# Second norm and router inside the projection's block, rows kept in chunk order, overflow lists built in the seventh expert

### What is the reference?

```python
def _hier_moe(x, w_group, b_group, w_expert, b_expert, w13, w2):
    pg = softmax(xf @ w_group + b_group)            # 4 groups, the best one is taken
    g = argmax(pg); wg = pg[g]
    le = (xf @ w_expert + b_expert).reshape(n_tok, 4, 8)[g]
    tv, ti = top_k(le, 2)                           # 2 of its 8 experts
    we = softmax(tv) * wg
    eid = g * 8 + ti
    ...
    hb = xf[toks] @ w13[e]                          # 1024 -> 1024
    y  = (silu(hb[:, :512]) * hb[:, 512:]) @ w2[e]  # 512 -> 1024
    return sum over the 2 experts of we * y
# h = h + mixer(rms(h, norm1)); h = h + _hier_moe(rms(h, norm2), ...); y = rms(h, norm_f)
```

### What does the change do?

The norm and the router become a class, `NormRoute`, whose instructions are issued inside the block of the projection. Each tile is squared and scaled as soon as its h is ready. The scaled rows are stored with the columns of one chunk side by side. The router's weights are padded to 64 columns, the two halves of the chunks go to two halves of the array, and a folding matmul adds them. The overflow lists (`list_more`) are built on VectorE in the seventh expert; the first quads use `near`, which needs the ranks alone. The hidden rows are stored in the order in which they are turned. The overflow loop stands inside an `If`. Loads of the last ring slots are issued at the end of the projection's matmuls. Clearing blocks are replaced by clears on GpSimd inside the next block.

```diff
-def out_proj_phase(k, mix, wo, behind):
+def out_proj_phase(k, mix, wo, behind, last_units, place, route):
...
-        acc = k.ps(ctx, "op_acc", [P, TILES, 2, 512])
+        acc = k.ps(ctx, "op_acc", [P, 5, 512])
+        small = k.ps(ctx, "op_small", [P, 512])
+        nr = NormRoute(k, ctx, 0, place, route, pt, small)
...
+                nr.load(sp)
                 behind(sp)
+                sp.wait_ge(done, 3)
+                last_units(sp)
...
             def _(dve):
+                nr.own = Own(dve, nr.own_s)
                 for t in range(2):
                     dve.wait_ge(done, t + 1)
...
+                    nr.invert(dve, t, t + 1)
+                    nr.scale(dve, t + 1, t)
...
+                nr.leave_v(dve, 0)
+                nr.invert(dve, 2, 3)
+                nr.scale(dve, 3, 2)
+                nr.leave_v(dve, 1)
+                nr.leave_v(dve, 2)
+                nr.choose(dve)
...
+class NormRoute:
+    def scale(self, dve, n, t):
...
+        def columns(a):
+            return a.rearrange("p (n c) -> p c n", c=KC)
...
+        self.k.nc.vector.scalar_tensor_tensor(out=self.xn[0:r, t, :].rearrange("p (c n) -> p c n", c=KC),
+                                              in0=columns(self.k.h[0:r, t, :]), scalar=self.rstd[0:r, t:t + 1],
+                                              in1=columns(self.gain[0:r, :]), op0=ALU.mult, op1=ALU.mult).then_inc(self.normed, 1)
...
+        def products(tiles, lo, hi):
+            pe.wait_ge(self.left_a, tiles)
+            pe.wait_ge(self.left_v, tiles)
+            for c in range(4):
+                for half in range(2):
+                    last = T.matmul(small[64 * half:64 * half + 64, lo:hi], self.w[:, 4 * half + c, :],
+                                    self.xT[:, 4 * half + c, lo:hi], start=c == 0, stop=c == 3)
+            last.then_inc(self.logits_t, 1)
...
+        turn(0)
+        turn(1)
+        pe.wait_ge(self.loaded, 96)
+        products(2, 0, 256)
+        turn(2)
+        folds(1, (0, 1))
+        products(3, 256, NTOK)
+        folds(2, (2,)).then_inc(self.logits, 1)
...
+        own.inc(V.tensor_scalar(self.over[:], rank[:], SLOT - 0.5, FAR, ALU.is_ge, ALU.mult))
+        own.do(V.scalar_tensor_tensor(out=route["near"][:], in0=ef[:], scalar=float(SLOT), in1=rank[:], op0=ALU.mult, op1=ALU.add))
+        own.inc(V.tensor_tensor(route["near"][:], route["near"][:], self.over[:], ALU.add))
...
 def experts_phase(k, li, route, ring, place):
-                    last = nc.tensor.matmul(hps[64 * q:64 * q + 64, j * SLOT:(j + 1) * SLOT], hid[strip, j:WIDE:4],
+                    last = nc.tensor.matmul(hps[64 * q:64 * q + 64, j * SLOT:(j + 1) * SLOT], hid[strip, 64 * j:64 * j + 64],
...
-                    last = nc.tensor.matmul(xps[:].rearrange("p a b -> p (a b)")[:, c * n:(c + 1) * n], xn[0:r, t, c:D:KC],
+                    last = nc.tensor.matmul(xps[:].rearrange("p a b -> p (a b)")[:, c * n:(c + 1) * n], xn[0:r, t, c * P:(c + 1) * P],
...
         def more(eng, body):
+            eng.wait_ge(listed, 1)
             total = eng.value_load(route["total"][:], min_val=0, max_val=MORE)
-            with eng.Fori(0, MORE_ROUNDS) as i:
-                with eng.If(MORE_ROUND * i < total):
...
+            with eng.If(0 < total):
+                with eng.Fori(0, MORE_ROUNDS) as i:
+                    with eng.If(MORE_ROUND * i < total):
...
                         own.inc(V.tensor_tensor(pick[b][:, t, 0:n], one[0][:, t, 0:n], one[1][:, t, 0:n], ALU.add))
+                    own.sync()
+                    dve.sem_inc(picked, 1)
+                    for t in range(TILES):
                         own.inc(V.tensor_scalar(part[:, t, 0:n], one[0][:, t, 0:n], route["weight"][:, t, 0:1], None, ALU.mult))
...
-                    V.tensor_tensor(hid[HI, :], gu[b % 2][HI, 0:WIDE], act_g[HI, :], ALU.mult).then_inc(hidden, 1)
+                    V.tensor_tensor(by_turn(hid[HI, :]), columns(gu[b % 2][HI, 0:WIDE]), columns(act_g[HI, :]), ALU.mult).then_inc(hidden, 1)
...
+                    if b == QUAD + 2:
+                        list_more()
...
-def glu_phase(k, zT, glu, rest, behind):
+def glu_phase(k, zT, glu, rest, behind, freed, place, route):
-        acc = k.ps(ctx, "glu_ps", [P, 4, 2, 512])
+        acc = k.ps(ctx, "glu_ps", [P, 2, 2, 512])
...
             out_proj_phase(k, mix, wo, early)
-            k.clear()
-            moe_layer(k, 0, routes[0], ring, place, RING - 3)
-        k.clear()
+            out_proj_phase(k, mix, wo, early, late, place, route)
+            experts_phase(k, 0, route, ring, place)
```

More of the change, by code:

```diff
@@ L40 @@
 SLOT = 32
+PAD = 8
+NL = PAD + NE
+MOST = NTOK // SLOT
+FAR = 4096.0
 MORE = (2 * NTOK - 1) // (SLOT + 1)
@@ L184, in _, with clear_within @@
                     pool.sem_clear(range(lo, hi + 1))
+    def clear_within(self, pool):
+        for n in self.dirty:
+            pool.sem_clear(range(n, n + 1))
+        self.dirty = []
     def sem(self, name):
@@ L1059, in product @@
                     for half in range(2):
-                        out = acc[64 * half:64 * half + 64, 2, 0, :] if t == 2 else acc[:, t, half, :]
+                        out = acc[64 * half:64 * half + 64, 4, :] if t == 2 else acc[:, 2 * t + half, :]
                         last = nc.tensor.matmul(out, mixT[:, c, P * t:P * t + ROWS[t]],
@@ L1102, in _, with sb @@
                     h = k.h[0:NS, 2, half * 512:(half + 1) * 512]
-                    nc.vector.tensor_tensor(h, acc[64 * half:64 * half + 64, 2, 0, :], h, ALU.add)
+                    nr.own.inc(nc.vector.tensor_tensor(h, acc[64 * half:64 * half + 64, 4, :], h, ALU.add))
+                nr.own.sync()
+                dve.sem_inc(nr.h_ready, 1)
+                nr.leave_v(dve, 0)
[4 more added lines that the diff above has]
+                nr.choose(dve)
 def moe_route(k, ctx, li):
+    def sb(name, shape, dt=F32):
+        return k.sb(ctx, f"{name}{li}", shape, dt)
     return {
[L1109 to L1114, removed]
+        "near": sb("near", [P, TILES, 2]), "dest": sb("dest", [P, TILES, 2]), "weight": sb("weight", [P, TILES, 2]),
+        "experts": sb("experts", [1, 64], I32), "total": sb("total", [1, 1], I32),
+        "lane": sb("lane", [P, P]), "quad": sb("quad", [P, QUADS]), "limits": sb("limits", [P, MOST]),
+        "oh": sb("oh", [P, TILES, 2, NE]), "rank": sb("rank", [P, TILES, 2]), "ef": sb("ef", [P, TILES, 2]),
+        "cnt": sb("cnt", [P, NE]),
     }
@@ L1149, in __init__ @@
         self.mix = self.all[:, 0:TILES * MIX_W].rearrange("p (t d) -> p t d", t=TILES)
[L1152 to L1176, removed]
@@ new lines, in __init__ @@
+        self.gain = sb("gain", [P, D])
+        self.w, self.bias, self.before = sb("wr", [P, KC, 64]), sb("br", [P, NL]), sb("before", [P, P])
+        self.fold, self.ones, self.count_up = sb("fold", [P, NL]), sb("ones", [P, P]), sb("count_up", [P, NE])
+        self.ss, self.ms, self.rstd = sb("ss", [P, 4]), sb("ms", [P, 4]), sb("rstd", [P, 4])
+        self.lT, self.lg = sb("lT", [P, TILES * P]), sb("lg", [P, TILES, NL])
+        self.gmax, self.gidx = sb("gmax", [P, TILES, 8]), sb("gidx", [P, TILES, 8], U32)
@@ new lines, in __init__ @@
+        self.sel = self.gain[:, 0:TILES * 2 * NE].rearrange("p (t j e) -> p t j e", t=TILES, j=2)
+        names = ("made cleared blank loaded gained h_ready squared inverted rooted warm normed turned left_a left_v "
+                 "logits_t logits_c logits shifted exps delta chosen counted own")
+        (self.made, self.cleared, self.blank, self.loaded, self.gained, self.h_ready, self.squared, self.inverted, self.rooted,
+         self.warm, self.normed, self.turned, self.left_a, self.left_v, self.logits_t, self.logits_c, self.logits, self.shifted,
+         self.exps, self.delta, self.chosen, self.counted, self.own_s) = (k.sem(f"r{li}_{n}") for n in names.split())
@@ new lines, in __init__, with load @@
+        self.own = None
+    def load(self, sp):
+        li, k = self.li, self.k
+        sp.dma_start(self.gain[:], k.i["norm2"][li].partition_broadcast(P)).then_inc(self.gained, 16)
+        sp.wait_ge(self.blank, 2)
+        for dst, src in ((self.w[:, :, 0:GROUPS], k.i["moe_w_group"][li].rearrange("(p c) n -> p c n", c=KC)),
+                         (self.w[:, :, PAD:NL], k.i["moe_w_expert"][li].rearrange("(p c) n -> p c n", c=KC)),
+                         (self.bias[:, 0:GROUPS], k.i["moe_b_group"][li].partition_broadcast(P)),
+                         (self.bias[:, PAD:], k.i["moe_b_expert"][li].partition_broadcast(P)),
+                         (self.before[:], k.c["before"]), (self.fold[:], k.c["fold"])):
+            sp.dma_start(dst, src).then_inc(self.loaded, 16)
@@ new lines, in tables @@
+    def tables(self, pool):
+        G, route = self.k.nc.gpsimd, self.route
+        G.memset(self.w[:], 0.0).then_inc(self.blank, 1)
+        G.memset(self.bias[:], NEG).then_inc(self.blank, 1)
+        G.memset(self.lT[:], 0.0).then_inc(self.cleared, 1)
```

(77 more changed lines are left out.)

388 lines of the change are left out of this document (207 added, 181 removed).

### What does the profiler show before the change?

How to read it: one execution, slowest core, us unless ns; L and a number is a source line. 1 busy time by engine, 2 the same in 40 slices (tenths; PEclk the granted TensorE clock), 3 DMA queues, 4 the chain that set the end, 5 groups by cost and what they waited for, 6 DMA issues and landing times. The chain is left out here.

```text
span 1684.6 us, 26396 instructions
## 1 busy us (share of the span) xinstructions
PE 1376.3 (82%) x11415; PEld 853.2 (51%) x11415; DVE 559.9 (33%) x1374; ACT 233.1 (14%) x481; POOL 76.9 (5%) x88
## 2 busy tenths in 40 slices
PE   7999887957999999899745457995699989998873
PEld 4556663344655555556325346544465546554531
DVE  1025554042122212221228998124312231222112
ACT  1011112010000100011114133202010010001101
POOL 0100101000000000000002900000000000000000
PEclk9999878965778877877865578896677887788886
DMA  7422554742799999999932002635289999999992
GB/s 232 150 75 75 165 161 154 314 168 119 325 427 426 427 428 426 427 427 426 427 116 57 0 1 101 234 148 218 83 355 428 427 426 427 428 427 427 426 426 112
DMA packets 70142, 465.18 MB, mean 276 GB/s; under 512 B 14940, under 2 KB 32604, under 8 KB 44764
## 3 DMA queue, kind: packets, MB, share of 16 engines
q1 hardware_dynamic: 67572, 461.53, 67.2%
q10 hardware_dynamic: 2448, 1.87, 0.4%
HBM read 456.66 MB, written 6.72 MB: 275 GB/s over the span
## 5 line engine op out<-in xcount | busy, mean ns | idle before, releaser
L1434 PE MATMUL xps<-pick_e,token_rows 128*128 128x128 f32 (+1 forms) x768 | 254.7, 483 | 30.0 <-DVEq L1646 16.9
L1434 PEld LDWEIGHTS xps<-pick_e,token_rows 128*128 128x128 f32 (+1 forms) x768 | 201.7, 327 | 85.6 <-issue 42.5
L1410 PE MATMUL gu<-ring,xgT_e 128*32 128x256 f32 x3456 | 217.5, 406 | 23.8 <-DMA ring<-in_moe_w 22.2
L1410 PEld LDWEIGHTS gu<-ring,xgT_e 128*32 128x32 f32 x3456 | 117.8, 118 | 115.8 <-issue 29.0
L1426 PE MATMUL yps<-ring,hidT_e 128*32 128x256 f32 x1376 | 121.2, 512 | 21.3 <-DVE hidT_e L1659 19.4
L454 PE MATMUL z_ps<-win_ring,xT 128*128 128x384 f32 x384 | 127.5, 488 | 0.8 <-PEq L224 0.8
L1418 PE MATMUL hps<-ident,hid_e 32*64 32x32 f32 x1024 | 73.5, 287 | 34.5 <-DVE hid_e L1653 34.5
L1418 PEld LDWEIGHTS hps<-ident,hid_e 32*64 32x64 f32 x1024 | 66.1, 209 | 67.5 <-DVE hid_e L1653 53.0
L1653 DVE TENSOR_TENSOR hid_e<-gu,act_g_e 64x256 f32<-64x256 f32 x64 | 27.3, 427 | 216.1 <-ACT act_g_e L1587 212.9
L454 PEld LDWEIGHTS z_ps<-win_ring,xT 128*128 128x128 f32 x384 | 71.6, 190 | 49.3 <-issue 2.7
L1624 DVE COPY xgT_e<-xps 128x512 f32<-128x512 f32 x16 | 11.1, 692 | 247.3 <-PE xps L1434 247.3
(11 more groups left out here) (370 smaller groups left out, 1517.7 us busy)
## 6 DMA issues: line engine op xcount, KB each, us to landing
ring<-in_moe_w SPq DMA_DIRECT2D x151, 2048.0 KB, 26.4
wg_first<-in_moe_w SPq DMA_DIRECT2D x21, 2048.0 KB, 26.5
wg_rest<-in_moe_w SPq DMA_DIRECT2D x20, 2048.0 KB, 27.4
win_ring<-in_w_in_even SPq DMA_DIRECT2D x12, 1536.0 KB, 10.6
ring<-in_w_out_even SPq DMA_DIRECT2D x4, 1536.0 KB, 11.3
wg_first<-in_s_w_glu SPq DMA_DIRECT2D x2, 2048.0 KB, 10.4
wg_rest<-in_s_w_glu SPq DMA_DIRECT2D x2, 2048.0 KB, 14.7
kv<-in_cache_k SPq DMA_DIRECT2D x8, 256.0 KB, 3.6
```

The lines of the kernel that those rows point to most:

```text
L1410: last = nc.tensor.matmul(out[STRIP[q], 0:WIDE], x[:, c, :], units[half][:, at:at + WIDE], start=c == 0, stop=c == KC - 1)
L1434: last = nc.tensor.matmul(xps[:].rearrange("p a b -> p (a b)")[:, c * n:(c + 1) * n], xn[0:r, t, c:D:KC], rows_of[0:r, t, 0:n], start=t == ...
```

### How fast was the old version?

| | |
|---|---|
| median of three runs | 1687.6 us |
| the profiled execution's own time | 1686.48 us |
| its span | 1684.6 us |
| mean granted TensorE clock, share of full | 0.799 |
| TensorE busy | 1376.3 us (82%) |
| VectorE / ScalarE busy | 559.9 us (33%) / 233.1 us (14%) |
| HBM read | 456.66 MB, mean 275 GB/s read and written |

### What was predicted before the run?

The weight stream was taken to bind inside the experts, so the serial stretch before the first release counts. Layer 0 33.5, layer 1 26.5 and ends 9 made 69 us saved: 1619 us, range 1600 to 1640.

### Did it help?

The kernel now needs 3.4% less time.

The kernel took 1629.89 us, the median of four runs (1628.54 to 1633.12), against 1688.01 us of the kernel before: a ratio of 0.966, 95% interval 0.9636 to 0.9684, so 58 us less. The profiled execution's span is 1626.3 us, against 1684.6, at a mean granted TensorE clock of 0.845 of full, against 0.799.

The account below looks back on a forecast made before the run.

Parts of the forecast that it names:

- What bounds the kernel: Experts stages: the weight stream binds at 426 to 428 GB/s, so the serial stretch from projection to first slot release counts.
- Logits 16 us earlier in layer 0 and 9 in layer 1: Projection to logits: tile-by-tile norm and two column halves save 9 us (27 to 18) in layer 1, about 16 in layer 0.
- Lists gone from the path, 7 us a layer, and 2.5 us from the choice and the early pick: Count matrices to one-hots 2 us instead of 9; shorter choice and signalling the pick before the weights, about 2.5 us per layer.
- First gather 4 us shorter: First gather of each layer: about 12 us instead of 16.3 for 48 records, without columns at stride 8.
- Stream's gap at the second gather, 4 us a layer: Second gather, while the weight stream still has a gap (slice 11 at 325 GB/s): 4 us saved per layer.
- Ends, 9 us: After the last update, between layers and before the final norm: skipping the empty loop and one clearing block saves about 9 us.
- The list in the seventh expert and the strided hidden write cost nothing: Expert 7's list: 8 us of VectorE, free under the stream; if both held TensorE back, near 1717 us; slower chance 0.02.

### Why was the prediction right, and where its terms were not?

The kernel became 58 us faster (1688.0 to 1629.9 us); 69 us had been forecast, 1619 us with a range of 1600 to 1640. The mechanism was the forecast one, the time came in the upper half of the range, and two of its terms missed in opposite directions. The main cause is that the serial stretch between each projection and the first release of a weight slot became 17 us shorter in each layer (64.1 to 46.7 us and 69.5 to 52.4 us by the traces), where a slot is one of the nine buffers through which the experts' weights pass, while the weight stream behind it, at 427 GB/s, simply started earlier. With the overflow lists alone put back into that stretch, 5.8 us of VectorE's time a layer, the stretch grew by 5.9 us or more and the kernel took 1638.3 us: what stands in it is paid in full, while in the seventh expert the same work costs at most 1.0 to 1.5 us a layer. The second cause is that the weight stream lost its idle part at the start, 7.8 and 6.6 us; with the order of the rows alone put back the second gather took 15.9 instead of 8.5 us, the stream lost 7.7 and 8.9 us again, and the kernel took 1645.8 us. The third is the skipped empty overflow loop; with the loop run again it took 1636.2 us. The prices don't simply add: with the lists, the order of the rows, the loop and the tile-by-tile norm all undone the kernel took 1660.2 us, 30 us more than with the change, where the four alone sum to 39. The one block, the logits on two halves of the array, the shorter choice and the early pick have no run of their own.

- **What bounds the kernel.** The forecast had the experts bound by the weight stream and only the stretch before the first release as counting. That held: the stretch from first release to last down result changed by no more than the idle part at its start, although the hidden turns of every expert and nearly every gather became much faster.
- **Logits 16 us earlier in layer 0 and 9 in layer 1.** This is the step that failed: 6.7 us were measured in both. For layer 1 it had 18 us behind the projection, and 20.2 came. For layer 0 it never read the old time, which was 21.3 us and not layer 1's 27: 16 us less would have left 5.3, and 14.6 came. It took the two tiles that are finished early as nearly free. In the trace after, the second tile's turn waits 3.7 us for a copy standing behind a scaling and an update in VectorE's queue, and the scaling with rearranged columns takes 2.09 us a full tile where it took 1.3 with the rows in their original order. With the norm alone held back until h of all tiles was there, the logits came 5.4 us later in layer 0 and 1.2 in layer 1 (hardly more than that layer varies between traces), and the kernel took 1637.9 us, 8 us more than with the change: by the trace the head start is worth 5 to 7 us over both layers, less than the forecast's 25 us for earlier logits needed.
- **Lists gone from the path, 7 us a layer, and 2.5 us from the choice and the early pick.** Right: logits to one-hots fell by 7.9 and 7.8 us, one-hots to gather by 1.5 us.
- **First gather 4 us shorter.** It was 1.2 us. A gather's record (one weight load and 128 columns) took 0.34 us with strided weights at a granted clock of 0.50; the contiguous one takes 0.31 at 0.50 and 0.18 at 1.00. The forecast put the whole difference to the logits' 0.18 us down to the stride, but the logits' records carry 36 columns, and in layer 1 they took their 0.18 us at 0.50. At 1.2 GHz the stride was hardly the limit. That the clock holds the first gather is shown by the gathers after: three ran at 0.50, one of them in the middle of layer 1's experts, and took 15.06 us each, and thirteen ran at 1.00 and took 8.5. With four matmuls added to the choice the clock in the gather stayed at 0.50 and its time at 15.1 us, so no run shows how to raise it.
- **Stream's gap at the second gather, 4 us a layer.** It gave 7.8 and 6.6, since the second gather, now at full clock, took 8.5 instead of 16.0 us: 7.5 us less and not 4. The mechanism was right and its size was low.
- **Ends, 9 us.** 7.8 us came, of which 6.8 are the loop by the kernel that runs it again; the clearing blocks at these two places were worth 1.0 at most. The faster combine at the end of layer 0, 1.8 us at a higher clock, was not in the sum and is luck: with the lists put back alone the combine took 6.9 us in both layers, with the loop run again 8.6 us in both.
- **The list in the seventh expert and the strided hidden write cost nothing.** Nearly right: the hidden product grew from 427 to 598 ns and the list takes 5.8 us and not 8, and the stretch under the stream is 7 us shorter with both in it; with the list taken out of it, it was 1.0 and 1.5 us shorter still, which bounds the list's cost.

In sum the stretches before the first release had been put at 52 us and gave 34.6; the stream gave 14.4 instead of 8, and the ends with the combine 9.8 instead of 9. A shortfall of 17 us met a surplus of 7, of which nearly 2 are the combine's luck. The forecast stayed in its range because the range was 20 us to either side.

### What carries over to other kernels?

When a stage is bound by a stream that starts on a release, look for the serial chain before the release and for the places shortly after it where the stream runs dry; work that moves from there into the saturated part is nearly free. Price each layer's or stage's chain from its own rows, and price queue order too: work handed to an in-order engine early can stand in front of the step that the next engine waits for. A matmul group that follows an idle stretch has to be priced at the clock granted there, since the same layout change was worth 1.2 us where 1.2 GHz was granted and 7.5 us where the new layout ran at 2.4.

### What was not expected of the hardware?

A strided weight operand cost its own time and the clock too. A gather's float32 record with a column step of 32 bytes took 0.34 us from start to start at a granted clock of 0.50 and 0.30 at 1.00, on average over the sixteen gathers before; with contiguous columns it took 0.31 and 0.18. So the stride costs 0.12 us a record at full clock and 0.03 at half. And the clock did not stay: with all four parts undone the second gather of layer 0 began at 1.00, and though TensorE is recorded as busy throughout, the clock fell:

```profile
407.40:410.00 2.60, 2.60 (x13) 2.35 (x10) 1.89 (x7) 0.38 (x1) 0.00 (x0) 1.00 1.01 422
410.00:413.00 3.00, 3.00 (x10) 2.37 (x10) 0.00 (x0) 0.00 (x0) 0.00 (x0) 0.74 1.02 437
413.00:423.30 10.30, 10.30 (x33) 8.03 (x34) 0.01 (x1) 0.01 (x1) 0.00 (x0) 0.50 1.01 429
```

It averaged 0.57 and 0.59 in the second gathers before and 0.61 with the order put back alone; the contiguous gather in the same place ran at 1.00 throughout, as did all thirteen contiguous gathers that began at 1.00. The down products behind the strided gather then took 3.2 to 3.6 us, where they took 1.9 us behind the contiguous one.

The Trainium skill, SBUF — State Buffer, section "Door 1: The DMA port swizzle", states that SBUF has lines of 16 bytes and that each access that crosses to a new line pays a penalty. By that rule both orders that the change replaced, 32 bytes between columns in the gather and 16 in the hidden turns, should be slow, and the traces agree: at a granted clock of 1.00 a gather's record took 0.30 against 0.18 us, and sixteen hidden turns 1.14 against 0.65 us. The turns of the norm, which read the same 32-byte step, show little sign of it: eight of them took 1.16 us with the step and 1.09 us contiguous at 1.00, and in layer 1 at 0.50 the first two tiles' turns took 1.97 and 1.94 us with either order.

The added matmuls raised the granted clock to 0.76 in the stretch in which they ran, and it was 0.50 in the gather behind it. What keeps it up is left open.
